# A hybrid decoder step on 8 cores: scaling moved into the transposes' evacuation, state loads moved, mixer operations reordered

## The edit

The final scaling by gain and 1/rms leaves the eight in-place operations on xT. For each block of 128 rows a one-row matmul turns 1/rms into a column, ScalarE copies it to SBUF, and VectorE multiplies by it and by a broadcast gain table while it copies the transposed block out of PSUM. The state loads move from the start to the place between FFN 1 and the mixer of tile 0. In the mixer PZ(0) and PZ(1) move up, LN stands ahead of Q, and W_in's blocks are loaded in the new order.

```diff
-        gu_seq = (... + [(win, win_b, i) for i in range(6)] +
+        gu_seq = (... + [(win, win_b, i) for i in (0, 1, 4, 2, 5, 3)] +
...
+                     lambda e, sm: e.dma_start(out=gf_bc[:, :], in_=gfbc_d[:, :]).then_inc(sm, 16)],
...
-        for blk in range(4):        # sconv -> stg_st -> transposes -> usbf
-        ...
-        for blk in range(2):        # spool -> stg_st -> transposes -> psext
-        ...
+        def load_states():
+            ...                     # the same two loops
...
             Z(0)
             Z(1)
+            PZ(0)
             CONV(0)
             Z(2)
             STAT(0)
+            PZ(1)
             CONV(1)
             Z(3)
             STAT(1)
             CONV(2)
-            PZ(0)
             STAT(2)
             CONV(3)
-            PZ(1)
             STAT(3)
+            LN()
             for g in range(4):
                 Q(g)
-            LN()
             OUT()
...
         def final(t):
-            for c in range(KC):
-                P.op("dve", lambda e, c=c: e.scalar_tensor_tensor(
-                    out=xT[:, c, 0:N], in0=xT[:, c, 0:N], scalar=cc(C_GF + c), in1=rstd[:, 0:N],
-                    op0=ALU.mult, op1=ALU.mult), ...)
             for b in range(nblk):
+                bd = bank_d.next()
+                P.pe_group([(... e.matmul(ps[bd][0:rows, 0:1], lhsT=rstd[0:1, b * 128:b * 128 + rows],
+                                          rhs=ones32[0:1, 0:1], start=True, stop=True), ...)], ...)
+                P.op("act", ... e.activation(out=rcol[so][0:rows, 0:1], in_=ps[bd][0:rows, 0:1], func=AF.Copy), ...)
                 for half in range(2):
                     # four transposes of xT into ps[bk]
-                    P.op("act", ... e.activation(
-                        out=stg_out[so][0:rows, half * 512:(half + 1) * 512], in_=ps[bk][0:rows, :], func=AF.Copy), ...)
+                    P.op("dve", ... e.scalar_tensor_tensor(
+                        out=stg_out[so][0:rows, half * 512:(half + 1) * 512], in0=ps[bk][0:rows, :],
+                        scalar=rcol[so][0:rows, 0:1], in1=gf_bc[0:rows, half * 512:(half + 1) * 512],
+                        op0=ALU.mult, op1=ALU.mult), ...)
...
             ffn(N, C_GM)
+            if t == 0:
+                load_states()
             mixer(t)
```

More of the change, by code:

```diff
@@ L232, in build_program @@
     invc_d = din("invc", (128, 4 * 16))
+    gfbc_d = din("gfbc", (128, D))
     yp = dout("yp", (SEQ, D))
@@ L260, in build_program @@
         invc = sb("invc", (128, 4 * 16))
+        gf_bc = sb("gf_bc", (128, D))
+        ones32 = sb("ones32", (128, 8))
+        rcol = [sb(f"rcol{i}", (128, 8)) for i in range(2)]
         mhalf = sb("mhalf", (128, 8))
@@ L309, in build_program @@
         r_mhalf = R()
+        r_rcol = [R(), R()]
         r_xT = [R(f"xT{c}") for c in range(KC)]
@@ L401, in mk_loads @@
             return ("pool", ld0, [], post0), ("sp", ld1, [chunk_res[key]], None)
-        gu_seq = ([(wgu[0], wgu_b[0], j) for j in range(JC)] + [(win, win_b, i) for i in range(6)] +
+        gu_seq = ([(wgu[0], wgu_b[0], j) for j in range(JC)] + [(win, win_b, i) for i in (0, 1, 4, 2, 5, 3)] +
                   [(wout, wout_b, i) for i in range(4)] + [(wgu[1], wgu_b[1], j) for j in range(JC)])
@@ L421, in build_program @@
                      lambda e, sm: e.dma_start(out=invc[:, :], in_=invc_d[:, :]).then_inc(sm, 16),
-                     lambda e, sm: e.dma_start(out=wpool_f[:, :], in_=wpool[:, :]).then_inc(sm, 16)],
+                     lambda e, sm: e.dma_start(out=wpool_f[:, :], in_=wpool[:, :]).then_inc(sm, 16),
+                     lambda e, sm: e.dma_start(out=gf_bc[:, :], in_=gfbc_d[:, :]).then_inc(sm, 16)],
               sem_misc, writes=[r_consts, r_ident32, r_invc, r_wpf])
@@ L427, in build_program @@
         P.op("dve", lambda e: e.memset(mhalf[:, :], EPS), writes=[r_mhalf])
+        P.op("dve", lambda e: e.memset(ones32[:, :], 1.0), writes=[r_ones])
         P.op("dve", lambda e: e.memset(ones_rms[:, :], 1.0 / D), writes=[r_ones])
@@ L444, in build_program @@
                     op0=ALU.mult), reads=[r_ident32, r_consts], writes=[r_diag])
-        for blk in range(4):
[L447 to L458, removed]
@@ L459, in build_program @@
-        for blk in range(2):
[L460 to L471, removed]
+        def load_states():
+          for blk in range(4):
+              P.dma("sp", [lambda e, sm, blk=blk: e.dma_start(out=stg_st[0:120, :], in_=sconv[blk * 120:(blk + 1) * 120, :]
+                                                               ).then_inc(sm, 16)], sem_st, writes=[r_stgst])
+              b = bank_t.next()
+              P.pe_group([(lambda e, c=c, b=b: e.transpose(out=ps[b][:, c * 128:c * 128 + 120],
+                                                           in_=stg_st[0:120, c * 128:(c + 1) * 128],
+                                                           identity=ident32[0:120, 0:120]), [r_stgst, r_ident32])
+                          for c in range(4)], writes=[r_ps[b]])
+              for c in range(4):
+                  P.op("act", lambda e, c=c, b=b, blk=blk: e.activation(
+                      out=usbf[:, c, blk * 4:(blk + 1) * 4, 0:CH],
+                      in_=ps[b][:, c * 128:c * 128 + 120].rearrange("p (s r) -> p s r", r=CH), func=AF.Copy),
+                      reads=[r_ps[b]], writes=[r_usbf[c]])
+          for blk in range(2):
+              P.dma("sp", [lambda e, sm, blk=blk: e.dma_start(out=stg_st[0:120, :], in_=spool[blk * 120:(blk + 1) * 120, :]
+                                                               ).then_inc(sm, 16)], sem_st, writes=[r_stgst])
+              b = bank_t.next()
+              P.pe_group([(lambda e, c=c, b=b: e.transpose(out=ps[b][:, c * 128:c * 128 + 120],
+                                                           in_=stg_st[0:120, c * 128:(c + 1) * 128],
+                                                           identity=ident32[0:120, 0:120]), [r_stgst, r_ident32])
+                          for c in range(4)], writes=[r_ps[b]])
+              for c in range(4):
+                  P.op("act", lambda e, c=c, b=b, blk=blk: e.activation(
+                      out=psext[:, c, blk * 8:(blk + 1) * 8, 0:PH],
+                      in_=ps[b][:, c * 128:c * 128 + 120].rearrange("p (s r) -> p s r", r=PH), func=AF.Copy),
+                      reads=[r_ps[b]], writes=[r_psext[c]])
@@ L816, in final @@
             col0, N = TILES[t]
-            for c in range(KC):
-                P.op("dve", lambda e, c=c: e.scalar_tensor_tensor(
-                    out=xT[:, c, 0:N], in0=xT[:, c, 0:N], scalar=cc(C_GF + c), in1=rstd[:, 0:N],
-                    op0=ALU.mult, op1=ALU.mult), reads=[r_xT[c], r_rstd, r_consts], writes=[r_xT[c]])
             nblk = (N + 127) // 128
@@ L824, in final @@
                 so = rr_stgo.next()
+                bd = bank_d.next()
+                P.pe_group([(lambda e, bd=bd, rows=rows, b=b: e.matmul(ps[bd][0:rows, 0:1], lhsT=rstd[0:1, b * 128:b * 128 + rows],
+                                                                      rhs=ones32[0:1, 0:1], start=True, stop=True), [r_rstd, r_ones])],
+                           writes=[r_ps[bd]])
+                P.op("act", lambda e, bd=bd, rows=rows, so=so: e.activation(out=rcol[so][0:rows, 0:1], in_=ps[bd][0:rows, 0:1], func=AF.Copy),
+                     reads=[r_ps[bd]], writes=[r_rcol[so]])
                 for half in range(2):
@@ L829, in final @@
                         identity=ident32[:, :]), [r_xT[half * 4 + cl], r_ident32]) for cl in range(4)], writes=[r_ps[bk]])
-                    P.op("act", lambda e, bk=bk, rows=rows, half=half, so=so: e.activation(
-                        out=stg_out[so][0:rows, half * 512:(half + 1) * 512], in_=ps[bk][0:rows, :], func=AF.Copy),
-                        reads=[r_ps[bk]], writes=[r_stgo[so]])
+                    P.op("dve", lambda e, bk=bk, rows=rows, half=half, so=so: e.scalar_tensor_tensor(
+                        out=stg_out[so][0:rows, half * 512:(half + 1) * 512], in0=ps[bk][0:rows, :], scalar=rcol[so][0:rows, 0:1],
+                        in1=gf_bc[0:rows, half * 512:(half + 1) * 512], op0=ALU.mult, op1=ALU.mult),
+                        reads=[r_ps[bk], r_rcol[so], r_consts], writes=[r_stgo[so]])
                 fns = []
@@ L986 @@
     shared["invc"] = invc
+    shared["gfbc"] = np.ascontiguousarray(np.broadcast_to(np.asarray(inp["norm_final"], np.float32)[None, :], (128, D)))
     in_maps = []
```

## The computation

```python
x = x + 0.5 * swiglu(rmsnorm(x, g1), w1g, w1u, w1d)
h = rmsnorm(x, gm)
z = h @ w_in + b_in
u = z[..., :C] * sigmoid(z[..., C:2*C])                 # conv group, C = 512
c = silu(layernorm(depthwise_causal_conv(concat(conv_prev, u), w_dw, b_dw), ln_g, ln_b))
p = z[..., 2*C:]                                        # pool group
d = trailing_mean(concat(pool_prev, p), windows=(2, 4, 8, 16)) - p
q = (per group d @ w_pool) * pool_scale
x = x + concat(c, q) @ w_out + b_out
x = x + 0.5 * swiglu(rmsnorm(x, g2), w2g, w2u, w2d)
y = rmsnorm(x, norm_final)                              # D = 1024, D_FF = 2816
# also returned: the last 30 conv inputs and the last 15 pool inputs of every sequence
```

## Where the time went without the edit

| what | value |
|---|---|
| time, median of 3 runs | 1846.45 us |
| profiled execution: own time | 1847.06 us |
| profiled execution: span of the slowest core | 1845.4 us |
| TensorE matmul busy | 1423.6 us (77%) |
| VectorE busy | 582.0 us (32%) |
| ScalarE busy | 444.0 us (24%) |
| GpSimd busy | 393.8 us (21%) |
| matmuls of the down projection, idle before them | 39.5 us, of which 27.1 us for weights |
| W_out matmuls, idle before them | 62.0 us, of which 60.8 us for the LayerNorm's output |

### One profiled run, no edit

How to read it: one execution, slowest core, us unless ns; L and a number is a source line. 1 busy time by engine, 2 the same in 40 slices (tenths; PEclk the granted TensorE clock), 3 DMA queues, 4 the chain that set the end, 5 groups by cost and what they waited for, 6 DMA issues and landing times.

```text
span 1845.4 us, 22362 instructions; the slowest of 8 cores (1834.2 to 1845.4 us)
## 1 busy us (share of the span) xinstructions
PE 1423.6 (77%) x7404; PEld 732.3 (40%) x7404; DVE 582.0 (32%) x1004; ACT 444.0 (24%) x763; POOL 393.8 (21%) x434
## 2 busy tenths in 40 slices
PE   0286568578689886996999599699859969984995
PEld 0143234234244443443454244345424434552452
DVE  4332112422233314323322432332243323324332
ACT  0131113311041233104123311411332132133211
POOL 1033112233123021311310131131023213202320
PEclk9989889789889997997999799799979979997997
DMA  9569995599835413552551245345215434521531
GB/s 185 137 122 220 210 204 132 104 222 244 200 124 170 159 46 103 169 171 97 168 170 58 91 160 162 110 162 172 83 52 176 161 125 160 174 90 45 160 110 59
DMA packets 69348, 261.40 MB, mean 142 GB/s; under 512 B 7880, under 2 KB 8136, under 8 KB 69205
## 3 DMA queue, kind: packets, MB, share of 16 engines
q1 hardware_dynamic: 57109, 220.12, 36.0%
q0 software_dynamic: 12128, 39.85, 14.5%
HBM read 250.94 MB, written 50.06 MB: 163 GB/s over the span
## 4 chain that ended last, share of the span: by engine, by line
PE 30%; DMA 19%; DVE 14%; POOL 14%; ACT 12%; issue 10%; DVEq 1%; POOLq 0%; ACTq 0%; SPq 0%
PE ps L585 13%; POOL sb_sg L577 10%; PE ps L641 6%; DVE sb_sg L573 6%; DMA sb_ds<-wd 6%; ACT sb_sg L575 5%; DMA sb_gu<-wgu 4%; DMA wgu_b<-sb_gu 4%; PE ps L783 4%; DVE sb_rstd L558 3%; DMA sb_stgi<-xp 2%; DMA wd_b<-sb_ds 1%; PE ps L827 1%; POOL sb_sA L726 1%; ACT L556 1%
## 5 line engine op out<-in xcount | busy, mean ns | idle before, releaser
L568 PE MATMUL ps<-sb_xn,sb_gu 128*128 128x432 bf16 (+1 forms) x1760 | 354.8, 344 | 64.9 <-DVE sb_hbuf L579 56.8
L585 PE MATMUL ps<-sb_hbuf,sb_ds 128*128 128x432 bf16 (+1 forms) x1760 | 332.2, 351 | 39.5 <-DMA sb_ds<-wd 27.1
L565 PE MATMUL ps<-sb_xn,sb_gu 128*128 128x432 bf16 (+1 forms) x1760 | 359.3, 348 | 1.4 <-DMA sb_gu<-wgu 1.3
L577 POOL TENSOR_TENSOR sb_sg<-sb_sg,sb_rstd 128x432 f32<-128x432 f32 (+1 forms) x220 | 238.4, 1084 | 439.7 <-ACT sb_sg L575 439.2
L579 DVE TENSOR_TENSOR sb_hbuf<-ps,sb_sg 128x432 bf16<-128x432 f32 (+1 forms) x220 | 132.2, 601 | 497.6 <-POOL sb_sg L577 497.6
L575 ACT ACTIVATE sb_sg<-sb_sg 128x432 f32<-128x432 f32 (+1 forms) x220 | 122.6, 557 | 578.8 <-DVE sb_sg L573 578.7
L568 PEld LDWEIGHTS ps<-sb_xn,sb_gu 128*128 128x128 bf16 x1760 | 159.1, 97 | 254.7 <-issue 141.6
L585 PEld LDWEIGHTS ps<-sb_hbuf,sb_ds 128*128 128x128 bf16 x1760 | 174.9, 100 | 195.2 <-issue 59.4
L565 PEld LDWEIGHTS ps<-sb_xn,sb_gu 128*128 128x128 bf16 x1760 | 174.2, 99 | 152.9 <-issue 14.5
L548 POOL TENSOR_TENSOR sb_sq<-sb_xT 128x432 bf16<-128x432 f32 (+1 forms) x60 | 56.1, 941 | 546.4 <-DVE sb_xT L589 239.9
L641 PE MATMUL ps<-sb_ubf,sb_diag 128*128 128x432 bf16 (+1 forms) x620 | 122.0, 358 | 18.7 <-ACT sb_ubf L627 14.3
(11 more groups left out here) (109 smaller groups left out, 831.5 us busy)
## 6 DMA issues: line engine op xcount, KB each, us to landing
sb_gu<-wgu_b SPq DMA_DIRECT2D x176, 512.0 KB, 3.4
sb_ds<-wd_b SPq DMA_DIRECT2D x64, 704.0 KB, 4.6
sb_gu<-wgu POOLq DMA_DIRECT2D x44, 512.0 KB, 15.1
wgu_b<-sb_gu SPq DMA_DIRECT2D x44, 512.0 KB, 11.5
sb_gu<-win_b SPq DMA_DIRECT2D x24, 512.0 KB, 3.5
sb_ds<-wd POOLq DMA_DIRECT2D x16, 704.0 KB, 13.5
wd_b<-sb_ds SPq DMA_DIRECT2D x16, 704.0 KB, 8.1
sb_gu<-wout_b SPq DMA_DIRECT2D x16, 512.0 KB, 3.2
```

Of the source, the lines that this page charges most:

```text
L565: P.pe_group([(lambda e, kc=kc, wt=wt, bg=bg: e.matmul(ps[bg][:, 0:N], lhsT=wt[:, 0, kc, :], rhs=xn[:, kc, 0:N], start=(kc == 0), stop=(kc ...
L568: P.pe_group([(lambda e, kc=kc, wt=wt, bu=bu: e.matmul(ps[bu][:, 0:N], lhsT=wt[:, 1, kc, :], rhs=xn[:, kc, 0:N], start=(kc == 0), stop=(kc ...
L577: P.op("pool", lambda e, si=si: e.tensor_tensor(out=sg_t[si][:, 0:N], in0=sg_t[si][:, 0:N], in1=rstd[:, 0:N], op=ALU.mult), reads=[r_sg[si ...
L585: P.pe_group([(lambda e, j=j, wt=wt, bd=bd: e.matmul(ps[bd][:, 0:N], lhsT=wt[:, j, :], rhs=hbuf[:, j, 0:N], start=(j == 0), stop=(j == JC ...
```

## Expected

The prediction took TensorE, busy 77% of the span, as the bound, so its idle places in order count. Terms: 1846.5 + 13 (state loads) - 33 (mixer) - 6 (final norm) = 1820 us, range 1797 to 1844.

## Measured

The edit saved 2.2% of the run time.

The changed kernel took 1806.32 us (median), the kernel before 1847.85 us: a ratio of 0.9782, with a 95% interval of 0.9763 to 0.9801, or some 41 us.

The account below looks back on a forecast made before the run.

Parts of the forecast that it names:

- LN ahead of Q: Mixer: LN starts at once, but Q's evictions stand behind it on ScalarE and Q(2), Q(3) wait, estimate 4 us.
- State loads: Start and tile 0: tokens come some 22 us earlier, Z(0) runs some 35 us later; net about 13 us lost.
- Final norm: Each tile's end: the first scaling leaves the transposes' 5.94 us wait, statistics stay; 1 to 1.5 us a tile, 6 us.
- Mixer: All five tiles: early pool work and LN starting at once return 7 us a tile, less in tile 0, about 33 us.
- The forecast's part from the last statistics to W_out: Mixer's end: TensorE's 12.9 us wait before LN goes, against an estimated 4 us for Q(2), Q(3) waiting for banks.
- the last two STATs lose their filler (about 2 us): Mixer: the last two statistics steps lose the work that filled their wait, a cost of about 2 us a tile.
- Tile 0: Tile 0's mixer: returns less than the 7 us of other tiles, because weights pace the work there.
- The slower case, 1853 us: Deferred loads stall TensorE 45 us instead of 35; VectorE delays the convolutions, so the mixer returns only 2 us a tile.

## Looking back

### Why the prediction was right in direction and short in the mixer

The forecast was 1820 us, 27 us less than before, in a range of 1797 to 1844 us; the changed kernel took 1806 us, some 41 us less. The gain of 2.0 to 2.4% lies at the edge between two outcomes of the forecast, within 2% (chance 0.64) and faster by over 2% (0.28).

The main cause of the measured 41 us is one move: the pool projections PZ(0) and PZ(1) ahead of the first and second convolution. With that move alone the kernel before took 1807 us, 0.9792 of its time, where the whole change took 0.9782; the five mixers fell from 442.7 to 400.6 us. The rest of the change nearly cancels: added up over the stages, that move alone returns 38 us and the whole change 35 us. The deferred state loads cost about 13 us, the final norm returns 6 to 7.5 us, and LN ahead of Q does nothing in tiles 1 to 4; the remainder lies in tile 0, whose stages differ by 2 to 3 us from kernel to kernel.

- **State loads, forecast 13 us lost: right.** The forecast was that the start returns 22 us, and that the loads, placed between the first FFN and the mixer of tile 0, hold TensorE for 35 us behind the sync queue's copy-backs. By the stages the start returned 20.6 us and the mixer of tile 0 grew by 33.9 us, 13.3 us net. With the loads back at the start the kernel took 1791.0 us, 0.0099 of the time (18 us, give or take 5) less than the change.
- **Final norm, forecast 6 us: right.** The final stage still waits for square root and reciprocal; only the first scaling left the path. The transposes themselves no longer need 1/rms, but the new one-row matmul, which does, stands ahead of them in TensorE's order. The five final stages fell from 144.5 to 138.5 us; with the old final norm put back they took 146.0 us. The timed difference, 14 us give or take 9, is too wide to tell more.
- **Mixer, forecast 33 us from 7 us a tile and less in tile 0: this term was mis-sized.** The five tiles returned 9.6 (tile 0, taken where the state loads are at the start), 10.4, 10.1, 10.0 and 6.1 us, in all 46 us, 13 more than forecast, which is nearly all of the miss. The forecast's part from the last statistics to W_out, 12.9 us of waits less 4 us for Q's late evictions, was 8.9 us; tile 2 measured 23.1 to 15.3, 7.8 us. The step that failed is "the last two STATs lose their filler (about 2 us)". STAT is the pair of statistics matmuls behind each convolution, and the filler is the PZ matmuls that used to cover its wait. The stretch from Z(0) to the last statistics was charged 2 us for this and returned 1.4 us instead (48.0 to 46.6 us in tile 2). The new waits at STAT(2) and STAT(3) are there, 1.49 + 0.17 us each, but the forecast left out the wait of 3.96 us at the first convolution, CONV(0), that PZ(0) fills, and the lower clock behind it, which made CONV(0) take 8.22 instead of 5.83 us. With PZ(0) alone moved that stretch fell to 44.8 us and the kernel to 0.9934 of its time. W_out with its square sums returned another 0.8 us.
- **Tile 0, forecast to give less because weights pace it: the reason was wrong, the amount is open.** In its mixer TensorE waited for no weights, neither before nor after, on the core that each page shows. With the loads at the start it returned 9.6 us; with PZ moved alone it returned 6.6 us. Its second FFN, where TensorE does wait for weights (10.5 us before, 12.8 us now, on those cores), took 2.1 us longer by the medians, while the cores of one execution differ by some 6 us there.
- **LN ahead of Q, which the forecast charged 4 us for Q's evictions:** the charge was too high at W_out's start and is gone by its end. With Q put ahead of LN, W_out in tile 2 began 13.9 instead of 15.3 us after the last statistics, 1.4 us sooner, and then took 17.3 instead of 16.2 us, in part because its first matmuls then wait (0.62 us) for LN's last output, which every sum in W_out needs. With PZ put back late and LN first, the mixers of tiles 1 to 3 took 88.2, 88.1 and 87.9 us, as in the kernel before (88.4, 88.3 and 87.7): LN's place alone has no gain.
- **The slower case, 1853 us:** it had the loads stall TensorE for 45 us and the pool chain's waits on VectorE delay the convolutions. The stall was 33.9 us. A delay of the second kind shows in the tile with the decode columns (last section), which returned 6.1 us and not 2.

The lower clock after a wait is what the Trainium skill describes in "TensorE: Matmul & The Clock Gate", section "What's actually happening": a gate sets the array's clock by how busy the engine has been recently. The trace agrees: 1.00 before the wait at CONV(0), 0.50 behind it, and 1.00 throughout once the wait was filled. The move itself is what "Perfetto Trace Analysis" in the Trainium skill, section "Optimization Strategy", says may help: interleaving stretches of a kernel whose most contended engines differ. The trace agrees, as GpSimd's work in the first stretch rose from 3.18 to 10.25 us while that stretch became shorter.

### What to carry to other kernels

Where engines work strictly in program order, issue early what feeds a long chain on a slow engine, and put it into a place where the fast engine waits anyway: one move then removes two waits, and the slower clock behind the first. A load that leaves the start is not free where it lands; look at what stands ahead of it in its queue and behind it on the engine that consumes it (here 20.6 us were returned and 33.9 paid). When a filler is moved, price both ends, the place it leaves and the place it fills.

### What was not expected of the hardware

The tile with the decode columns returned 6.1 instead of 10 us. There an eviction that STAT(1) needs stands on ScalarE behind a pool operation that waits for VectorE and GpSimd (timeline of the changed kernel, tile 4):

```profile
1619.41 0.58 ACT L717 ACTIVATE sb_pext<-sb_pext,sb_consts 128x336 f32<-128x336 f32 x1 [5.92 <-DVE sb_pext L715]
...
1620.62 0.58 ACT L665 ACTIVATE sb_cbf<-ps,sb_consts 128x400 bf16<-128x400 f32 x1
...
1621.34 0.49 PE L672 MATMUL ps<-sb_cbf,sb_ones_ln 128*128 128x400 bf16 x1 [2.73 <-ACT sb_cbf L665]
```

TensorE waits 2.73 us here and 2.91 us at STAT(2), and CONV(3) behind that takes 7.14 us, where CONV(1) in the same tile takes 4.59 us. From 1634 to 1640 us, inside CONV(3), the granted clock is 0.68; during CONV(1) it is 1.00. That the lower clock is the cause of those 7.14 us was read from the trace, not tried.
